# A hybrid decoder step on eight cores: attention scores and pooled groups taken from weight products made once per layer

**Profile.** How to read it: one execution, slowest core, us unless ns; L and a number is a source line. 1 busy time by engine, 2 the same in 40 slices (tenths; PEclk the granted TensorE clock), 3 DMA queues, 4 the chain that set the end, 5 groups by cost and what they waited for, 6 DMA issues and landing times.

```text
span 1975.2 us, 35596 instructions; the slowest of 8 cores (1962.2 to 1975.2 us)
## 1 busy us (share of the span) xinstructions
PE 1917.2 (97%) x12040; PEld 949.8 (48%) x12040; DVE 1012.2 (51%) x1877; ACT 608.2 (31%) x1278; POOL 384.4 (19%) x900
## 2 busy tenths in 40 slices
PE   6999999999999999999999999999999999989997
PEld 2555544444454444444444555444545455544445
DVE  4556564333656564333566667433355565643335
ACT  3454232112551132112563223211145322321113
POOL 2112222111111222111112233111111223311100
PEclk9999999999999999999999999999999999999998
DMA  8877967654545558658689788844454678864422
GB/s 183 125 107 101 153 89 104 78 76 63 66 58 78 67 67 106 76 75 151 112 181 178 130 138 140 116 76 75 75 87 82 117 124 140 139 108 73 73 46 91
DMA packets 112462, 203.67 MB, mean 103 GB/s; under 512 B 17184, under 2 KB 28192, under 8 KB 112160
## 3 DMA queue, kind: packets, MB, share of 16 engines
q0 software_dynamic: 85248, 169.91, 58.6%
q1 hardware_dynamic: 27040, 31.49, 6.4%
HBM read 357.45 MB, written 15.21 MB: 189 GB/s over the span
## 4 chain that ended last, share of the span: by engine, by line
PE 89%; DMA 3%; DVE 3%; ACT 2%; issue 2%; DVEq 0%; SPq 0%; ACTq 0%
PE bank L721 58%; PE bank L712 28%; DMA aC<-x_p 2%; DMA scr<-st_p 1%; PE bank L732 1%; DVE hT L1061 1%; PE bank L820 1%; PE bank L863 1%; DMA xT<-x_p 1%; ACT scr L1008 0%; DVE xT L1061 0%; DVE aP L1168 0%; DVE scr L1146 0%; ACT aA L931 0%; DVE scr L1135 0%
## 5 line engine op out<-in xcount | busy, mean ns | idle before, releaser
L721 PE MATMUL bank<-hT,wring 128*128 128x512 bf16 (+1 forms) x7008 | 1316.9, 343 | 5.9 <-DVE aA L1202 2.6
L721 PEld LDWEIGHTS bank<-hT,wring 128*128 128x128 bf16 x7008 | 590.2, 98 | 652.3 <-issue 15.6
L1245 POOL DMA_DIRECT2D wring<-w_in x352 | 187.8, 543 | 787.9 <-PE bank L712 524.6
L1020 ACT ACTIVATE scr<-bank 128x512 f32<-128x512 f32 (+1 forms) x240 | 125.2, 522 | 549.8 <-PE bank L721 549.8
L1213 DVE TENSOR_TENSOR scr<-bank,scr 128x512 f32<-128x512 f32 x160 | 95.6, 598 | 278.3 <-PE bank L712 275.9
L712 PE MATMUL bank<-mgR,wring 128*128 128x512 bf16 (+2 forms) x832 | 132.8, 318 | 2.1 <-DVE xT L1226 2.1
L712 PE MATMUL bank<-aP,wring 128*128 128x512 bf16 (+1 forms) x640 | 127.3, 342 | 2.4 <-DVE aP L1168 2.4
L712 PE MATMUL bank<-aC,wring 128*128 128x512 bf16 (+1 forms) x640 | 127.7, 343 | 1.7 <-DVE aP L1168 1.7
L712 PE MATMUL bank<-aA,wring 128*128 128x512 bf16 (+1 forms) x640 | 127.3, 342 | 0.0
L1211 DVE TENSOR_TENSOR scr<-bank,scr 128x512 f32<-128x512 f32 (+1 forms) x80 | 47.8, 597 | 153.6 <-PE bank L712 145.8
L1095 DVE TENSOR_TENSOR scr<-bank,scr 128x512 f32<-128x512 f32 (+1 forms) x80 | 47.7, 597 | 111.0 <-PE bank L721 101.4
(11 more groups left out here) (131 smaller groups left out, 1606.7 us busy)
## 6 DMA issues: line engine op xcount, KB each, us to landing
wring<-w_in POOLq DMA_DIRECT2D x352, 256.0 KB, 7.2
mgR<-ck POOLq DMA_DIRECT2D x32, 512.0 KB, 9.5
mgR<-cv POOLq DMA_DIRECT2D x32, 512.0 KB, 8.6
wring<-w_kv POOLq DMA_DIRECT2D x32, 256.0 KB, 13.0
wring<-w_bc POOLq DMA_DIRECT2D x32, 256.0 KB, 6.0
wring<-w_bp POOLq DMA_DIRECT2D x32, 256.0 KB, 6.7
wring<-w_ba POOLq DMA_DIRECT2D x32, 256.0 KB, 6.0
wring<-w_o POOLq DMA_DIRECT2D x32, 256.0 KB, 4.4
```

The costliest lines, as they stand in the source:

```text
L721: ins_ = pe.matmul(out, wgt(block_no, kc), hT[:, kc, t.col:t.col + t.n], start=(kc == 0), stop=(kc == KC - 1))
L1020: a.activation(out=sg[:, 0:n], in_=bk(st, 0)[:, 0:n], func=AF.Sigmoid).then_inc(mine, 1)
L1245: g.dma_start(out=wring[:, issued % RING, 0:src.shape[1]], in_=src).then_inc(dsem["W%d" % (issued % RING)], 16)
```

**Starting point.**

| | before |
|---|---|
| median time of three executions | 1967.84 us |
| the slowest core's span in the profiled execution | 1975.2 us |
| spans of the eight cores | 1962.2 to 1975.2 us |
| mean granted TensorE clock, by core | 0.989 to 0.995 |
| PE busy | 1917.2 us, 97% |
| DVE / ACT / POOL busy | 1012.2 / 608.2 / 384.4 us |
| chain of work that ended last | PE 89%, DMA 3%, DVE 3%, ACT 2% |
| moved by DMA | 203.67 MB; HBM read 357.45 MB |

**Computes.**

```python
def layer(x, mem_k, mem_v, conv_prev, pool_prev, pos, ...):
    h = rmsnorm(x, norm_g)
    z = h @ w_in                                   # 1024 -> 11264
    hc, bc, cc, gc, hp, gp, q, ga, mc, mp, ma = jnp.split(z, idx, axis=-1)
    ...
    p_ext = jnp.concatenate([pool_prev, hp], axis=1)
    mixed = causal_multiscale_pool(p_ext, pos)     # mean over the last 2, 4, 8 or 16 rows, minus the row, by group
    pooled = jnp.einsum('btgc,gcd->btgd', mixed, pool_w)          # 4 groups of 256
    pool_br = (pooled * pool_scale * jax.nn.silu(gp)) @ w_br_pool
    s = jnp.einsum('bthd,bmhd->bhtm', qh, mem_k) * (256 ** -0.5)  # 4 heads, 256 keys
    p = jax.nn.softmax(s, axis=-1)
    o = jnp.einsum('bhtm,bmhd->bthd', p, mem_v)
    att_br = (o * jax.nn.silu(ga)) @ w_br_att
    merged = sigmoid(mc) * conv_br + sigmoid(mp) * pool_br + sigmoid(ma) * att_br
    return x + merged @ w_out, u_ext[:, -2:], p_ext[:, -15:]
```

**Modification.** Before the prompt's attention of a layer, a new step per head multiplies the transposed Q weight by that head's K^T (`fold_att`), and a new step per group multiplies the transposed hp weight by pool_w (`fold_pool`). The products are rounded to bf16. Those of layer 0's attention stay on chip for the first block; all are stored to buffers in HBM, from which the later uses load them as weight blocks (the load waits for the store). Scores of a prompt tile are then h times the product (32 matmuls of 256 columns in place of 16 of 512 and 8 of 256); the pooled group comes from the projection itself, means and the group's gate being applied after it, and the 4 matmuls by pool_w are left out for prompt tiles. The sample goes on as before and now loads Wq, the hp weights and pool_w for itself; its hp projection takes 79 columns instead of 64, the 15 ahead being the prompt's new state. In attention the order of items is changed, softmax is done in two halves per item, and the transposes and the product with V follow one item behind. In pooling the sample comes first in each group. Memory K and V of layer 1 are made in the pooling stage of the first block instead of its convolution stage.

```diff
+    def fold_att(l, J):
+        w = [blk(ins["wqT"][l, 2 * J + dc]) for dc in range(2)]
+        key = "fw" if l else "fa%d" % (J % 2)
+        staged = P.dma.get(key, 0)
+        st = P.add("foldA", banks=4, pe=4, act=4, l=l, J=J, w=w, key=key, staged=staged)
+        free(w, st)
+        P.add("fst", which="A", l=l, J=J, key=key, of=st, done=P.dma_done(key))
+        ready["A", l, J] = P.dma[key]
+    def fold_pool(l, g):
+        w = [blk(ins["wpT"][l, 2 * g + jj]) for jj in range(2)] + [blk(ins["pool_w"][l, g])]
+        staged = P.dma.get("fw", 0)
+        st = P.add("foldP", banks=4, pe=4, act=4, l=l, g=g, w=w, key="fw", staged=staged)
+        free(w, st)
+        P.add("fst", which="P", l=l, J=g, key="fw", of=st, done=P.dma_done("fw"))
+        ready["P", l, g] = P.dma["fw"]
...
+    def folded(which, l, J):
+        ids = [blk(ins["f_q" if which == "A" else "f_p"][l, J, q]) for q in range(2)]
+        key = "fa%d" % (J % 2) if (which, l) == ("A", 0) else "fw"
+        for i in ids:
+            made[i] = (key, ready[which, l, J])
+        return ids
...
+        if bno == 0:
+            items = [(t, hh) for hh in range(4) for t in (P0, P1)]
+        else:
+            items = [(P0, 0)] + [(S0, 0)] * sample + [(P0, 1)] + [(S0, 1)] * sample + [(P1, 0), (P1, 1)]
+            items += [(t, hh) for hh in (2, 3) for t in [P0] + [S0] * sample + [P1]]
...
+        def att_S(k, q, t, hh, w):
+            b = P.add("attS", banks=1, pe=1, act=2, dve=4, k=k, q=q, l=l, hh=hh, t=t, w=w, staged=bno == 0)
+            P.take(b, "e", E_SLOTS[q])
+            P.let_go(E_SLOTS[q], ("attS", "dve", b.end("dve")))
...
+                if bno == 0 and hh < 3:
+                    kv_head(0, hh + 1)
+                first = [None, None] if bno == 0 else folded("A", l, hh)
+                w_of[hh] = first + [blk(win(OFF_GA, 2 * hh + q)) for q in range(2)]
+                if sample:
+                    w_of[hh] += [blk(win(OFF_Q, 2 * hh + q)) for q in range(2)]
...
             if t.kind == "S":
-                st = P.add("sq", banks=2, pe=2, act=2, dve=1, l=l, hh=hh, w=w_of[hh])
+                st = P.add("sq", banks=2, pe=2, act=2, dve=1, l=l, hh=hh, w=w[4:6] + w[2:4])
             else:
-                k = len(aA_)
+                k = len(atts)
+                b0 = att_S(k, 0, t, hh, w)
                 if k >= 1:
-                    att_B()
-                c = att_T(k - 2) if k >= 2 else None
+                    att_T(k - 1)
+                b1 = att_S(k, 1, t, hh, w)
                 if k == 0 and late:
                     late.pop(0)()
-                st = P.add("attA", banks=4, pe=4, act=4, dve=2, l=l, hh=hh, t=t, w=w_of[hh])
-                P.take(st, "q", Q_SLOTS[k % 2])
-                for q in range(2):
-                    P.take(st, "g%d" % q, G_SLOTS[2 * (k % 3) + q])
-                aA_.append(st)
-                if c:
-                    att_C(k - 2, c)
+                st = att_G(k, t, hh, w)
+                atts.append([b0, b1, st])
+                if k >= 1:
+                    att_C(k - 1)
                 if late:
                     late.pop(0)()
+                if bno == 0 and t is P0 and hh < 3:
+                    fold_att(0, hh + 1)
                 if bno == 0 and k == 5:
                     P.add("kvm", dve=8)
+                if bno == 1 and k >= 4:
+                    fold_pool(1, k - 4)
                 if n_ >= 4:
                     bg(t)
-            if t is tiles[-1]:
-                free(w_of[hh], st)
+            if t is P1:
+                free([i for i in w if i is not None], st)
...
-            if bno == 0 and j >= 4:
-                kv_head(1, j - 4)
+            if bno == 0 and j < 7:
+                fold_pool(0, j - 3)
...
-        items = [(g, t) for g in range(4) for t in ([P0, S0, P1] if sample else [P0, P1])]
+        items = [(g, t) for g in range(4) for t in ([S0, P0, P1] if sample else [P0, P1])]
...
+            if t is items[0][1]:
+                w = folded("P", l, g) + [blk(win(OFF_GP, 2 * g + q)) for q in range(2)]
...
+            if t is P1:
+                if sample and g < 3:
+                    pool_B(behind.pop())
+                elif not sample:
+                    free(w, a)
+                if bno == 0:
+                    kv_head(1, g)
...
+                if bno == 0 and bi == 2 and 1 <= j <= 4:
+                    fold_att(1, j - 1)
...
+    for name in ("f_q", "f_p"):
+        ins[name] = nc.dram_tensor(name, [2, 4, 2, 128, 1024], BF16, kind="Internal").ap()
...
+                elif k == "foldA":
+                    w.wait_ge(sem[("kvK", "act")], kv_step("kvK", {"l": f["l"], "hh": f["J"]}).end("act"))
+                    for q in range(4):
+                        b = bank(st, q, "act", at["act"] + q + 1)
+                        for kc in (2 * q, 2 * q + 1):
+                            for dc in range(2):
+                                w.wait_ge(*w_landed(f["w"][dc]))
+                            i = mm(b[:, (kc % 2) * 256:(kc % 2 + 1) * 256], [(wgt(f["w"][dc], kc), KTp[:, 2 * f["J"] + dc, :]) for dc in range(2)])
+                        i.then_inc(mine, 1)
+                elif k == "foldP":
+                    for q in range(4):
+                        b = bank(st, q, "act", at["act"] + q + 1)
+                        for kc in (2 * q, 2 * q + 1):
+                            for jj in range(3):
+                                w.wait_ge(*w_landed(f["w"][jj]))
+                            i = mm(b[:, (kc % 2) * 256:(kc % 2 + 1) * 256],
+                                   [(wgt(f["w"][jj], kc), wring[:, f["w"][2] % RING, jj * 256:(jj + 1) * 256]) for jj in range(2)])
+                        i.then_inc(mine, 1)
...
+                elif k == "attS":
+                    t, q, h = f["t"], f["q"], h_parts(f["t"], st)
+                    b = bank(st, 0, "act", at["act"] + 2)
+                    if f["staged"]:
+                        w.wait_ge(sem[("foldA", "act")], of["foldA"][f["hh"]].end("act"))
+                    for tc in (2 * q, 2 * q + 1):
+                        for kc in range(KC):
+                            if f["staged"]:
+                                rhs = fold_of(f["hh"], kc // 4)[:, (kc % 4) * 256:(kc % 4 + 1) * 256]
+                            else:
+                                w.wait_ge(*w_landed(f["w"][kc // 4]))
+                                rhs = wring[:, f["w"][kc // 4] % RING, (kc % 4) * 256:(kc % 4 + 1) * 256]
+                            w.wait_ge(sem[("nmul", "dve")], h[kc])
+                            i = pe.matmul(b[:, (tc % 2) * 256:(tc % 2 + 1) * 256], hT[:, kc, t.col + tc * 128:t.col + (tc + 1) * 128], rhs,
+                                          start=(kc == 0), stop=(kc == KC - 1))
+                    i.then_inc(mine, 1)
...
+                    if issued in made:
+                        key, value = made[issued]
+                        w.wait_ge(dsem[key], value)
```

More of the change, by code:

```diff
@@ L126, in make_plan @@
     P = Plan()
-    blocks, freed = [], []
+    blocks, freed, made = [], [], {}
     def blk(ap2d):
@@ L189, in nsq, with nsum @@
         sq_parts[t.col] = (sq_parts[t.col] if lo else []) + [st]
-    def nsum(t, sq, inside=False):
-        st = P.add("nsum", banks=1, pe=1, act=2, t=t, sq=sq, parts=sq_parts[t.col], inside=inside)
+    def nsum(t, sq):
+        st = P.add("nsum", banks=1, pe=1, act=2, t=t, sq=sq, parts=sq_parts[t.col])
         sum_of[t.col] = st
@@ L301, in att_B, with att_G @@
+        atts = []
+        def att_S(k, q, t, hh, w):
+            b = P.add("attS", banks=1, pe=1, act=2, dve=4, k=k, q=q, l=l, hh=hh, t=t, w=w, staged=bno == 0)
+            P.take(b, "e", E_SLOTS[q])
+            P.let_go(E_SLOTS[q], ("attS", "dve", b.end("dve")))
+            if q == 0:
+                P.take(b, "p", P_SLOTS[k % 2])
+            return b
+        def att_G(k, t, hh, w):
+            g = P.add("attG", banks=2, pe=2, act=2, dve=2, k=k, l=l, hh=hh, t=t, w=w)
             for q in range(2):
-                P.take(b, "e%d" % q, E_SLOTS[q])
@@ L303, in att_B @@
-                P.let_go(E_SLOTS[q], ("attB", "dve", b.at["dve"] + 5 + 2 * q))
-            P.take(b, "p", P_SLOTS[k % 2])
-            aB_.append(b)
+                P.take(g, "g%d" % q, G_SLOTS[2 * (k % 3) + q])
+            return g
         def att_T(k):
-            b = aB_[k]
-            c = P.add("attT", banks=2, pe=2, act=2, a=aA_[k], b=b)
-            P.let_go(b.buf["p"], ("attT", "pe", c.end("pe")))
+            b0, b1, _ = atts[k]
+            c = P.add("attT", banks=2, pe=2, act=2, b=b1, b0=b0)
@@ L311, in att_T, with att_C @@
+            P.let_go(b0.buf["p"], ("attT", "pe", c.end("pe")))
             P.take(c, "pT", T_SLOTS[k % 2])
[L312 to L316, removed]
+            atts[k].append(c)
+        def att_C(k):
+            _, _, g, c = atts[k]
+            d = P.add("attC", banks=2, pe=2, dve=2, g=g, c=c, l=l, hh=g.f["hh"], t=g.f["t"])
```

(87 more changed lines are left out.)

276 lines of the change are left out of this document (155 added, 121 removed).

**Effect.** Faster: a run takes 1.4% less time than it did.

The changed kernel takes 1940.3 us (median of four executions, 1939.9 to 1941.7), the kernel before, with a fourth execution beside the three given above, 1969.1 us (1967.3 to 1971.5): a ratio of 0.9857, with a 95% interval of 0.9843 to 0.9871. The spans of the eight cores went from 1962.2 to 1975.2 us to 1931.2 to 1940.1 us.

The account below looks back on a forecast made before the run. The prediction took TensorE, busy for 97% of the span, as the bound: about 29 us less work, plus most of a 9.3 us wait gone, against some 8 us of new waits, net about 30 us, giving 1938 us, 8 in 10 between 1928 and 1955.

Parts of the forecast that it names:

- 29 us less work: Over attention and pooling: matmuls removed, less the new scores and the making of products, take about 29 us off TensorE.
- 9 us less of one wait: Sample's pooling: TensorE's wait for its means, 9.3 us, should mostly vanish, its pooled product coming two prompt tiles later.
- 8 us of new waits: Softmax with one item less of slack before its transposes, and extra blocks and stores where DMA is full: some 8 us.
- 33 us for making the products: Making all products: 256 matmuls of 256 columns in chains of two, 33 us more TensorE work.
- 12.5 us for attention: Prompt attention: Q (115.5 us) and old scores (33.3) go, new scores (119.8) come; 29 us saved before making products.
- 16 us for pooling: Prompt pooling: the product with pool_w goes, 32.8 us saved before the cost of making products.
- 117 ns per matmul of 256 columns: New prompt scores: 1024 matmuls in chains of eight, priced as long chains, 119.8 us; attention then saves 29 us.
- 130 ns as the bad case: New prompt scores at the price of chains of two: attention would save 16 us instead of 29.
- one of the places named: New waits expected before softmax's transposes, and where DMA is full: 200 to 250 us and the first sample attention.
- The other side: Weight ring: product loads queue behind stores, blocking later loads; adds 40 us, about 1980 us; slower by over 0.2%: 0.08.

**Why the prediction was right, and where its parts were off.**

The forecast was 1938 us in a range of 1928 to 1955, and the kernel takes 1940.3 us. Its mechanism holds, that TensorE's stream sets the time and less work in it shortens the kernel. Its sum had 29 us less work, 9 us less of one wait and 8 us of new waits, in all 30 us less. On one core the parts came out as 25.0 us less work, 2.4 us more idle time and 6.6 us less lost to a lowered clock, in all 29.2 us. The first two were short by 4 us each and the third was in no term, so that the forecast lies within some 2 us of the measurement is luck.

**Main cause: less work for TensorE.** Busy time less what a granted clock under 1 cost of it, TensorE's work, fell from 1904.6 to 1879.6 us on one core, 25.0 of the 29.2 us by which that core got shorter. Undoing the products for pooling alone brought 13.0 us of work back, those for attention alone 13.9 us, both 27.0 us; and running the matmuls that make them twice added 27.2 us of work and 26.0 us of time. With both undone and the new order kept, Q being projected one item ahead of its scores, the kernel takes 1977.1 us, the gain gone; some 7 us of that are a wait in pooling, and the lowered clock behind it, that the kernel before doesn't have.

**The saving of work was forecast as 29 us and is 25.** The prediction priced each group by busy time over count, 256 ns for a matmul with pool_w. Busy time holds the last 0.16 us of every run of matmuls, which overlaps the next run. From start to start a run of 4 such matmuls costs 0.86 us, not 1.03; 8 old score matmuls 0.87 us; 16 of 256 columns 1.75 us; 16 of 512 columns 3.45 us. With these, attention saves 32 x (3.45 + 0.87) - 64 x 1.75 - 8 x 1.75 = 12.2 us and pooling 32 x 0.86 - 8 x 1.75 = 13.5 us, 25.7 together, and the measurements are 13.9 and 13.0. With the 33 us for making the products shared between them, the prediction had 12.5 us for attention, where its errors cancelled, and 16 us for pooling: the product with pool_w, 32.8 us in the sum, costs 27.5 us, as its runs are short. What is left of the 4 us is the new order's own: with both products undone work was 2.0 us above the kernel before. The Trainium skill, "TensorE: Matmul & The Clock Gate", section "Wait — 56ns, not 53.3ns?", gives columns over 2.4 GHz plus about 2.5 ns from start to start, an estimate of 109.2 and 215.8 ns; the trace has 109.4 ns (1.75 over 16) and 215.6 ns (3.45 over 16), so it agrees.

**The new scores were priced at 117 ns per matmul of 256 columns, with 130 ns as the bad case** that would have taken 13 us of the gain. Neither came: at 109.4 ns they cost half of 215.6 ns and 1.6 ns more, 1.6 us over the 1024 of them.

**The wait of 9.3 us for the sample's means, forecast to vanish,** did vanish, but it was the slowest core's: the eight cores had 2.4 to 9.3 us of it, and core 1, the one put apart here, 3.8 us. With the sample put back to its old place in pooling it came back as 4.2 us, and the kernel took 4.0 us more. The 8 us of new waits came too, in one of the places named: 8.5 to 8.8 us on every core for the copy of the transposed softmax, where before had 0.7 us. Weights held TensorE for 3.7 us on one core and for 0 to 1.6 us on the others. In all, idle time rose from 50.5 to 52.9 us, where the prediction had it fall by 1 us.

**The granted clock was in no term, and gave 6.6 us.** In the trace before, TensorE runs at a lower clock after idle moments of the sample's blocks. Windows of core 1 in before (us, then PE, PEld, DVE, ACT, POOL busy, PEclk, DMA share, GB/s):

```profile
1050.00:1055.00 5.00, 3.06 (x37) 1.75 (x38) 4.12 (x12) 0.22 (x1) 0.70 (x3) 0.78 1.02 251
...
1235.00:1240.00 5.00, 3.46 (x42) 2.23 (x43) 4.02 (x9) 0.28 (x1) 0.00 (x0) 0.72 0.94 143
...
1550.00:1555.00 5.00, 4.79 (x36) 2.20 (x36) 2.93 (x9) 0.22 (x1) 2.72 (x7) 0.66 0.76 143
1735.00:1740.00 5.00, 4.35 (x40) 2.17 (x41) 4.58 (x7) 0.28 (x1) 0.00 (x0) 0.66 0.55 77
```

After has no such stretch on this core between 60 and 1920 us. The second and the fourth of these stand right behind TensorE's waits for the sample's means (1.88 us, ended at 1236.5, and 1.96 us, ended at 1734.4). With the sample put back to its old place in pooling they return, at 1234 to 1238 and 1698 to 1702 us, with a clock of 0.50 in the later half of each, and 3.2 us are lost again: that half is the sample's place. The first and the third stand in the sample's attention, behind waits of 1.36 and 1.00 us for VectorE, and don't return there. What removed them isn't settled: with both products undone in the new order 5.3 us more than in after were lost, but in part at other places, such as the waits for the prompt's means.

**The other side, a ring starved by loads that queue behind the stores of the products,** did not come about as a loss on every core, though 203.67 MB moved became 226.80 MB: the ring made TensorE wait for 3.7 us on the slowest core and 1.6 us at most on the others. But the slowest core sets the time, and in the profiled execution it is the one that the ring held longest. TensorE's timeline there (start, us, line, operation, count, and the wait before it), and then its windows:

```profile
1697.87 0.57 PE L772 MATMUL bank<-hT,wring 128*128 128x79 bf16 x8 [2.22 <-DMA wring<-w_in]
1699.13 1.55 PE L772 MATMUL bank<-hT,wring 128*128 128x79 bf16 x24 [0.69 <-DMA wring<-w_in]
...
1700.94 7.27 PE L772 MATMUL bank<-hT,wring 128*128 128x512 bf16 x24
```

```profile
1698.00:1700.00 2.00, 1.31 (x23) 1.15 (x22) 1.93 (x4) 0.38 (x3) 2.00 (x4) 0.51 1.04 171
1700.00:1702.00 2.00, 2.00 (x32) 1.35 (x30) 1.69 (x7) 0.66 (x4) 0.67 (x3) 0.50 1.10 171
1702.00:1704.00 2.00, 2.00 (x6) 0.72 (x5) 1.58 (x5) 0.00 (x0) 0.00 (x0) 0.50 1.06 166
1704.00:1706.00 2.00, 2.00 (x9) 0.82 (x8) 0.91 (x5) 0.60 (x1) 0.33 (x2) 0.78 1.13 163
```

Core 1 waited 0.75 us at the same step, kept a clock of 1.00 in these windows and was busy 5.34 us with the same 24 matmuls. The slowest core's two waits (2.9 us) and the 3.1 us of clock behind them, less the 0.75 us of core 1, are 5.2 of the 5.9 us that it took longer than core 1. In other executions another core was the slowest, and no trace shows whether the ring held it.

**Who pays and who gains.** The last matmul of each block's output projection on core 1 ended at 501.8, 945.6, 1452.5 and 1953.2 us before and at 511.8, 951.3, 1443.5 and 1923.7 us after. The first block got 10.0 us longer: it makes 12 of the 16 products (12 x 1.75 = 21.0 us) and has a quarter of the 54 us that they save (13.4 us). The second gained 4.3 us, the third 14.7 and the fourth 20.5.

**What to carry to other kernels.**

Two matrices that meet every tile can be multiplied once if enough tiles use the product: here 16 products cost 28 us and save about 54, and all of the gain falls in the later half, so with half as many tiles, by the same sum, there would be none (an estimate; no run shows it). Price a short run of matmuls from the start of one run to the start of the next, not by the busy time of its group, and take a wait from several cores, not from the slowest one alone. When a step is moved to hide one latency, count what it was hiding until then.

**What the runs showed of the hardware.**

A single wait can cost more than its length: after TensorE idled for 2.29 us the granted clock stood at 0.50 and then 0.66 in the two windows of 2 us behind it, and 16 matmuls took 5.06 instead of 3.45 us. With 25 such waits, 55.0 us, the busy time lost to the clock was 30.7 us on that core, against 4.7 us in the same arithmetic without them. And it didn't matter which operand was the weights: h as the stationary side with the product as the 256 moving columns (L921) ran from start to start in the same 1.75 us for 16 as the weights with K^T did (113.10 to 114.85 us on core 1 of the changed kernel).
